# A causal mask moved from TensorE to GpSimd in a fused decoder block, with a reordered start

**Profiler page.** The page is one execution under the profiler, slowest core; times in us unless marked ns, Lnnn a source line. Parts: engine busy times, 40 slices in busy tenths (PEclk is TensorE's granted clock), DMA queues, the critical chain, the costliest instruction groups (busy, mean ns, idle before and its releaser), DMA issues.

```text
span 2807.5 us, 58411 instructions; the slowest of 8 cores (2785.8 to 2807.5 us)
## 1 busy us (share of the span) xinstructions
PE 2622.0 (93%) x19134; PEld 1492.3 (53%) x19360; DVE 1477.1 (53%) x2874; ACT 1406.7 (50%) x2910; POOL 276.1 (10%) x358
## 2 busy tenths in 40 slices
PE   3799999998899999999988999999989999999998
PEld 2366666777444444444444666777664444444443
DVE  4677777778234833233227777777743374222112
ACT  5367667777523854135124766777772264112111
POOL 0000011112210011001000001011121101100100
PEclk8699999999999999999998999999989999999998
DMA  7111041102332797456411114110034348854522
GB/s 163 12 13 28 11 40 17 18 6 32 57 38 39 239 162 120 113 113 109 89 54 13 32 18 40 18 18 6 2 50 61 34 165 174 115 103 97 76 45 83
DMA packets 229001, 184.09 MB, mean 66 GB/s; under 512 B 107818, under 2 KB 198444, under 8 KB 228716
## 3 DMA queue, kind: packets, MB, share of 16 engines
q0 software_dynamic: 199712, 87.05, 25.5%
q1 hardware_dynamic: 29004, 93.29, 10.6%
HBM read 233.52 MB, written 33.55 MB: 95 GB/s over the span
## 4 chain that ended last, share of the span: by engine, by line
PE 85%; DVE 4%; issue 4%; DMA 3%; ACT 3%; SPq 0%; DVEq 0%; ACTq 0%; POOL 0%; POOLq 0%
PE ps L881 21%; PE ps L894 11%; PE ps L797 9%; PE ps L710 8%; PE ps L826 8%; PE ps L759 8%; PE ps L734 6%; PE ps L843 4%; PE ps L766 4%; PE ps L855 2%; DVE pmax L1169 2%; PE ps L713 1%; PE ps L800 1%; DMA qk<-mrow 1%; DMA xin<-x 1%
## 5 line engine op out<-in xcount | busy, mean ns | idle before, releaser
L1169 DVE TENSOR_REDUCE pmax<-ps 128x1 f32<-128x512 f32 (+3 forms) x1280 | 739.6, 607 | 217.0 <-PE ps L797 138.5
L953 ACT ACTIVATE pbf<-ps 128x512 bf16<-128x512 f32 (+1 forms) x1152 | 617.5, 572 | 215.3 <-PE ps L710 152.5
L881 PE MATMUL ps<-reg,wgu 128*128 128x512 bf16 x2756 | 611.6, 380 | 3.8 <-DMA wgu<-w_up 0.6
L797 PE MATMUL ps<-qk,qk 80*128 80x512 bf16 (+3 forms) x1280 | 437.1, 359 | 37.8 <-DVE pmax L1169 18.0
L710 PE MATMUL ps<-qk,qk 82*128 82x256 bf16 (+1 forms) x2304 | 449.9, 272 | 11.4 <-DMA qk<-mrow 11.4
L881 PEld LDWEIGHTS ps<-reg,wgu 128*128 128x128 bf16 x2816 | 275.1, 98 | 329.6 <-issue 10.3
L734 PE MATMUL ps<-vv,pbf 128*128 128x65 bf16 (+1 forms) x4352 | 386.8, 209 | 21.2 <-ACT pbf L953 16.2
L734 PEld LDWEIGHTS ps<-vv,pbf 128*128 128x128 bf16 x4352 | 296.8, 99 | 84.2 <-issue 38.5
L1229 DVE TENSOR_TENSOR actT<-ps,sg 128x512 bf16<-128x512 f32 x176 | 121.8, 692 | 406.2 <-PE ps L881 391.7
L894 PE MATMUL ps<-Wd,actT 128*128 128x512 bf16 x1380 | 313.2, 388 | 6.5 <-DVE actT L1229 4.9
L759 PE MATMUL ps<-reg,wsl 128*128 128x512 bf16 x932 | 281.3, 395 | 25.6 <-DVE ind L1097 8.1
(11 more groups left out here) (104 smaller groups left out, 2470.2 us busy)
## 6 DMA issues: line engine op xcount, KB each, us to landing
xin<-x SPq DMA_DIRECT2D x58, 512.0 KB, 4.3
wgu<-w_gate POOLq DMA_DIRECT2D x44, 512.0 KB, 7.1
wgu<-w_up POOLq DMA_DIRECT2D x44, 512.0 KB, 9.0
x1s<-tst SPq DMA_DIRECT2D x32, 512.0 KB, 3.1
xin<-x1s SPq DMA_DIRECT2D x32, 512.0 KB, 4.8
y<-tst SPq DMA_DIRECT2D x32, 512.0 KB, 3.1
wsl<-w_in POOLq DMA_DIRECT2D x48, 256.0 KB, 6.5
Wd<-w_down POOLq DMA_DIRECT2D x22, 512.0 KB, 10.6
```

Source lines behind the costliest of these rows:

```text
L797: ins = e.matmul(ps[:, bank, 0:k1 - 512 * pc], lhsT=q[0:80, b * 128:(b + 1) * 128], rhs=kx[0:80, 512 * pc:k1], start=True, stop=not diagonal)
L881: ins = e.matmul(ps[:, b0 + up, :], lhsT=wg[:, kc, w0:w0 + 128], rhs=h2T[:, kc, cs], start=(kc == 0), stop=(kc == 7))
L953: e.activation(out=PBF[us % NPB][:, 0:w], in_=ps[:, us % 3, 0:w], func=AF.Exp).then_inc(s_exp, 1)
L1169: e.tensor_reduce(out=pmax[a][:, b, pc:pc + 1], in_=ps[:, bank, 0:nk], axis=AX.X, op=ALU.max).then_inc(s_edve, 1)
```

**Starting point.**

| | us |
|---|---|
| median of 3 runs | 2816.38 (2806.84, 2816.38, 2991.84) |
| profiled execution, its own time | 2809.07 |
| span of its slowest core | 2807.5 |
| TensorE busy in the span | 2622.0 (93%) |
| VectorE, ScalarE, GpSimd busy | 1477.1, 1406.7, 276.1 |
| TensorE busy in the first 110 us | 52.9 |
| TensorE busy, 180 to 530 us (attention) | 332.5 of 350 |
| granted TensorE clock, 30 to 70, 70 to 110, 110 to 180, 180 to 320 us | 0.76, 0.71, 0.82, 1.00 |

**Task.**

```python
h = rms_norm(x, norm_mix_pre_g)
mq, mk, mv, dq, dk, dv, ga, gb = split(h @ w_in)          # w_in: 1024 x 5120
ya = moba_attention(mq, mk, mv)       # own block of 256 keys (causal) + the 3 best past blocks
yb = diff_attention(dq1, dq2, dk1, dk2, dv)   # softmax(q1 k1) - lam * softmax(q2 k2), causal
yb = rms_norm(yb, diff_subln_g) * 0.8
merged = sigmoid(ga) * (ya @ w_branch_a) + sigmoid(gb) * (yb @ w_branch_b)
x = x + rms_norm(merged @ w_out, norm_mix_post_g)
f = (silu(rms_norm(x) @ w_gate) * (rms_norm(x) @ w_up)) @ w_down      # 1024 -> 2816 -> 1024
x = x + rms_norm(f, norm_ffn_post_g)
# both attentions: logits = q.k / 8 - slope * (t_query - t_key), NEG where t_key > t_query
```

**Change tried.**

- The causal matmul behind the scores of a diagonal unit is gone. Instead GpSimd runs one `affine_select` over the two 128x128 diagonal tiles of that unit's probabilities, after the exponential; the product with the values waits for it. The guard passes keep their triangle.
- GpSimd now walks ORDER too, for the selects, the differential outputs, a part of the row maxima and the weight loads, all in one queue.
- Of the row maxima VectorE does the reduction alone; GpSimd negates and splits them.
- For the last group (chunks 112 to 127) VectorE does the squares and the scaling of the differential outputs, in place of ScalarE and GpSimd.
- The constants `ident` and `negtri` load ahead of the gains. TensorE's wait for the first memsets (`s_vv1`) stands at their first users, no longer at the start of a sequence.
- The q and k projections of group 1 may run ahead of the attention, and a projection is chosen by the model only where nothing else that is ready is due (3.0 is added to its rank).

```diff
@@ ORDER
-        plan += spread(qk, 0.5, 35.5)
+        plan += spread(qk, 0.5 if s > 1 else -40.0, 35.5 if s > 1 else 0.0)
...
-            out = [("exp", what)] + ([("fin", u.ch - 2)] if u.first and u.ch >= 2 else [])
+            out = [("prob", what)] + ([("fin", u.ch - 2)] if u.first and u.ch >= 2 else [])
...
+            done["prob", what] = self.after("pool", done["exp", what], 0.7) if u.last else done["exp", what]
...
-        name = min(now, key=lambda f: f[1])[2] if now else min(found)[2]
+        name = min(now, key=lambda f: f[1] + (3.0 if f[2] == "proj" else 0.0))[2] if now else min(found)[2]
@@ TensorE
-            e.wait_ge(s_vv1, 8 * (seq + 1))
             for kind, what in ORDER:
...
-                                       rhs=q[0:82, u.c * 256 + q0:u.c * 256 + q0 + nq], start=True, stop=not u.last)
-                        if u.last:
-                            ins = e.matmul(ps[:, sb, col:col + 128], lhsT=ident[:], rhs=negtri[:],
-                                           start=False, stop=True)
+                                       rhs=q[0:82, u.c * 256 + q0:u.c * 256 + q0 + nq], start=True, stop=True)
...
                     if what < 2:
                         e.wait_ge(s_trc, 16 * seq + 16)
-                    e.wait_ge(s_exp, us + 1)
+                        e.wait_ge(s_vv1, 8 * (seq + 1))
+                    if u.last:
+                        e.wait_ge(s_cau, chs + 1)
+                    else:
+                        e.wait_ge(s_exp, us + 1)
@@ VectorE
-                    e.tensor_reduce(out=rm, in_=pmax[a][:, 8 * b:8 * b + 8, :], axis=AX.X, op=ALU.max).then_inc(s_nm, 1)
-                    e.wait_ge(s_nm, 3 * m + 1)
-                    e.tensor_scalar(out=nmax[a][:, b, 0:8], in0=rm, scalar1=-1.0, scalar2=None,
-                                    op0=ALU.mult).then_inc(s_nm, 1)
-                    e.wait_ge(s_nm, 3 * m + 2)
-                    e.scalar_tensor_tensor(out=nmax[a][:, b, 8:16], in0=rm, scalar=-1.0, in1=nmax[a][:, b, 0:8],
-                                           op0=ALU.mult, op1=ALU.subtract).then_inc(s_nm, 1)
+                    e.tensor_reduce(out=rmax[a][:, 8 * b:8 * b + 8], in_=pmax[a][:, 8 * b:8 * b + 8, :], axis=AX.X,
+                                    op=ALU.max).then_inc(s_rm, 1)
@@ GpSimd
+            for kind, what in ORDER:
+                if kind == "fc" and what < 112:
+                    diff_outputs(seq, what // 16, what % 8)
+                elif kind == "qk" and UNITS[what].last:
+                    us = seq * NU + what
+                    e.wait_ge(s_exp, us + 1)
+                    p2 = PBF[us % NPB][:].rearrange("p (t n) -> p t n", t=2)[:, :, 0:128]
+                    e.affine_select(out=p2, in_=p2, pattern=[[0, 2], [1, 128]], compare_op=ALU.is_ge, fill=0.0,
+                                    base=0, channel_multiplier=-1).then_inc(s_cau, 1)
+                elif kind == "fill" and what[0] == "nm":
...
+                    e.tensor_tensor(out=nmax[a][:, b, 0:8], in0=zeros[:], in1=rm, op=ALU.subtract).then_inc(s_nm, 1)
+                    e.wait_ge(s_nm, 2 * m + 1)
+                    e.tensor_tensor(out=nmax[a][:, b, 8:16], in0=rm, in1=nmax[a][:, b, 0:8],
+                                    op=ALU.add).then_inc(s_nm, 1)
+                elif kind == "fill" and what[0] == "v" and what[2:4] == (3, 7):
+                    g = what[1]
+                    made(e, seq, ("v", g, 3, 0, 0))
+                    if g < 4:
+                        made(e, seq, ("ks", g, 0, 0, 0))
                     if g < 6:
-                        made(e, seq, ("ks", g - 2, 0, 0, 0))
...
+                        group_weights(seq, g + 2)
+                    if g == 3:
+                        e.wait_ge(s_dn, 16 * seq)
+                        merge_weights(0)
+                        merge_weights(1)
+                    elif g == 7:
+                        gate_up_weights(0)
+                        gate_up_weights(1)
@@ SyncE
         load_rows("n", 0, 0)
+        e.dma_start(out=ident[:], in_=c_ident).then_inc(s_const, 16)
+        e.dma_start(out=negtri[:], in_=c_negtri).then_inc(s_const, 16)
         e.dma_start(out=GA[:], in_=g_pre.partition_broadcast(128)).then_inc(s_ga, 16)
-        e.dma_start(out=ident[:], in_=c_ident).then_inc(s_const, 16)
         for k in range(1, 5):
             load_rows("n", 0, k)
-        e.dma_start(out=negtri[:], in_=c_negtri).then_inc(s_const, 16)
```

More of the change, by code:

```diff
@@ L73, in _host_consts @@
         kx[h, 12], kx[h, 13], kx[h, 14], kx[h, 15] = hi, lo, hi, lo
-        kx[h, 16:18] = 1.0
+        kx[h, 16], kx[h, 17] = 1.0, -1.0
         if h < 8:
@@ L287, in place @@
             u = UNITS[what]
-            self.pe = t + sum(columns(nq) + (columns(128) if u.last else 0) for _, _, nq in u.parts)
+            self.pe = t + sum(columns(nq) for _, _, nq in u.parts)
             done["qk", what] = self.pe
@@ L300, in place @@
         elif kind == "fb":
-            done["fb", what] = self.after("act", done["fin", what], 1.57)
+            if what < 112:
+                done["fb", what] = self.after("act", done["fin", what], 1.57)
+            else:
+                done["fb", what] = self.after("act", self.after("dve", done["fin", what], 0.75), 0.65)
         elif kind == "fc":
-            done["fc", what] = self.after("pool", done["fb", what], 1.0)
+            done["fc", what] = self.after(*(("pool", done["fb", what], 1.0) if what < 112 else ("dve", done["fb", what], 0.69)))
         elif kind == "nt":
@@ L306, in place @@
         elif kind == "fill" and what[0] == "nm":
-            done[what] = self.after("dve", 0.0, 0.7)
+            done[what] = self.after("pool", self.after("dve", 0.0, 0.18), 0.6)
         elif kind == "fill":
@@ L463, in build @@
     ln08 = ar.alloc("ln08", [128, 1], F32)
+    zeros = ar.alloc("zeros", [128, 8], F32)
     neglam = ar.alloc("neglam", [128, 1], F32)
@@ L508, in build @@
     dYG = [ar.alloc("dYG", [128, 2, 128], F32) for _ in range(2)]
+    dSQ7 = ar.alloc("dSQ7", [128, 2, 128], BF16)
     dSQ = ar.alloc("dSQ", [128, 2, 128], BF16)
@@ L557, in build @@
     s_ks = sem("gate_weights")
-    s_nm = sem("row_maxima")
+    s_rm = sem("row_maxima")
+    s_nm = sem("row_maxima_split")
     s_md = [[[sem("max_rows_%d_%d_%d" % (i, a, hf)) for hf in range(2)] for a in range(2)] for i in range(2)]
@@ L562, in build @@
     s_exp = sem("probabilities")
+    s_cau = sem("causal_probabilities")
     s_pv = sem("weighted_sums")
@@ L804, in program_pe @@
                     else:
-                        e.wait_ge(s_nm, 3 * (2 * (16 * seq + 2 * g + a) + b + 1))
+                        e.wait_ge(s_nm, 2 * (2 * (16 * seq + 2 * g + a) + b + 1))
                         ins = e.transpose(out=ps[0:16, bank, :].bitcast(BF16)[:, 0:128], in_=nmax[a][:, b, :],
@@ L911, in program_act @@
     def program_act(e):
-        e.wait_ge(s_cset, 3)
+        e.wait_ge(s_cset, 4)
         def norm_scale(seq, k):
@@ L957, in program_act @@
                     e.wait_ge(s_fin, 128 * seq + what + 1)
-                    for t in range(2):
+                    for t in range(2 if what < 112 else 0):
                         e.activation(out=dSQ[:, t, :], in_=dY[:, 2 * c + t, :], func=AF.Square,
@@ L1053, in program_dve @@
         e.memset(ln08[:], float(np.log(0.8))).then_inc(s_cset, 1)
+        e.memset(zeros[:], 0.0).then_inc(s_cset, 1)
         def norm_rows(seq, k):
@@ L1151, in program_dve @@
                     g, a, b = what[1], what[2], what[3]
-                    m = 2 * (16 * seq + 2 * g + a) + b
-                    rm = rmax[a][:, 8 * b:8 * b + 8]
                     emptied(e, seq, ("gr", g, a, 8 * b + 7, 2 * b + 1))
-                    e.tensor_reduce(out=rm, in_=pmax[a][:, 8 * b:8 * b + 8, :], axis=AX.X, op=ALU.max).then_inc(s_nm, 1)
-                    e.wait_ge(s_nm, 3 * m + 1)
-                    e.tensor_scalar(out=nmax[a][:, b, 0:8], in0=rm, scalar1=-1.0, scalar2=None,
-                                    op0=ALU.mult).then_inc(s_nm, 1)
-                    e.wait_ge(s_nm, 3 * m + 2)
-                    e.scalar_tensor_tensor(out=nmax[a][:, b, 8:16], in0=rm, scalar=-1.0, in1=nmax[a][:, b, 0:8],
-                                           op0=ALU.mult, op1=ALU.subtract).then_inc(s_nm, 1)
+                    e.tensor_reduce(out=rmax[a][:, 8 * b:8 * b + 8], in_=pmax[a][:, 8 * b:8 * b + 8, :], axis=AX.X,
+                                    op=ALU.max).then_inc(s_rm, 1)
+                elif kind == "fb" and what >= 112:
+                    c = what % 8
+                    f = 32 * seq + 24 + c
+                    e.wait_ge(s_fin, 128 * seq + what + 1)
+                    e.wait_ge(s_drs, 2 * f - 3)
+                    for t in range(2):
+                        e.scalar_tensor_tensor(out=dSQ7[:, t, :], in0=dY[:, 2 * c + t, :], scalar=1.0,
+                                               in1=dY[:, 2 * c + t, :], op0=ALU.mult, op1=ALU.mult,
```

(42 more changed lines are left out.)

**After the run.** Slower: a run takes 0.9% more time than it did.

The changed kernel takes 2840.48 us (median of 5 runs), before it was 2816.38 us: 1.009 of the time before, with a 95% interval of 1.0064 to 1.0117. So it is 24 us slower, and lies outside the range of 2745 to 2808 us.

What follows compares the result with a forecast made beforehand. The prediction took TensorE to set the pace in the attention stages. Its terms, 29 + 8 + 8 + 16 + 3 − 24 = 40 us, led from 2816 to about 2776 us, range 2745 to 2808 us.

Steps and rivals of the forecast that it cites:

- the term of 16 us for projections moved ahead and held back: Attention ramps and stages: group 1 projections run ahead, and others held back, fill TensorE's short waits; 16 us gained.
- the bursts: GpSimd's queue: weight loads of 0.9 us each, three or eleven in a row, block selects and starve TensorE; 15 us lost.
- matmuls less select: Attention stages: removing 512 causal matmuls from TensorE gains about 29 us, single selects on GpSimd cost 9 us.
- the start: Sequence starts: 8 us from the second sequence's memset wait, and 8 us of the 20.2 us wait for constants.
- Work taken off it there comes off the end: Attention stages: TensorE, busy 93% of the span, sets the pace, so removed TensorE work shortens the kernel.
- The strongest counter-case: Selects over 1.2 us or queued on GpSimd stall TensorE 0.4 us per chunk, 100 us; slower by over 2%: chance 0.06.
- the negation of the maxima on GpSimd: Row maxima: their short operations leave VectorE, whose waits cost TensorE little; 3 us gained.

**Why the prediction was wrong.**

The forecast was 2776 us, 40 us faster; the kernel took 2840 us, 24 us slower. The main cause is GpSimd's bursts of weight loads together with the projections moved ahead. With the loads issued one at a time and the projections of group 1 put back beside group 0, and all else as changed, the kernel took 2797.65 us, 43 us less and 0.9932 of the time before. The select itself is not the cause: with the mask back on TensorE and all else as changed the kernel took 2832.82 us, the same 1.009 of before.

The step that failed is the term of 16 us for projections moved ahead and held back. Moving them ahead cost 18.5 us instead, because TensorE then ran at half clock for longer in group 0, and the forecast had no term for the clock. The other terms were off by less: the bursts 24 us instead of 15, matmuls less select 8 us instead of 20, the start about 5 us instead of 16. These prices come from different kernels and need not add up exactly.

- **The bursts were seen, and under-priced.** The forecast charged 15 us for selects that stand behind rows of load issues of 0.9 us each. Spreading the loads alone gave 24 us (2816.18 us). TensorE waited 7.08 us for one select per sequence, 14 us in all, which is near the charge. What was left out is what the wait does to the clock: the granted clock fell during each stall and stayed low behind it, where group 3 lost 9.7 us in the two sequences, and 0.2 us with the loads spread. The Trainium skill, page "DMA: Bandwidth & Descriptors", section "SWDGE vs HWDGE vs iDMA", says that GpSimd builds the descriptors of its own DMAs in software. The trace agrees: eleven issues filled GpSimd from 359.02 to 368.14 us, and its next instruction came only then.
- **The projections moved ahead were booked as a gain, and were a loss.** This is the step with the wrong sign. Putting them back gave 18.5 us once the loads were spread (2816.18 to 2797.65 us, 1.0002 to 0.9932 of before, clear of noise); on the kernel after it gave 11.5 us by the medians, with overlapping intervals. Their TensorE time did not vanish, it only moved out of group 0. With them gone as well as the mask's matmuls, TensorE was granted half clock for 34.1 to 37.5 us at a stretch, against 20.5 to 23.9 us before, and at another place: no longer where VectorE is the busier engine, but where TensorE was busy 10.00 of 10 us. Put back with the loads spread, they took the clock's loss from 97.9 to 76.8 us, 21.1 us, and the whole span fell by 19.2 us. The prediction counted idle slots at full clock and took no term for the clock, although the page before showed clocks of 0.71 to 0.82 in just that ramp. The slots were also less even than it said: TensorE's idle time was 1.6 to 6.2 us in 70, not 3 to 5.
- **The matmuls were worth little.** The 512 causal matmuls were taken at 29 us, and the select that replaces them at 9 us. With both losses out of the way, the select's kernel took 2797.65 us and the one with the mask on TensorE 2805.53 us: 8 us, and at most 21 us by the intervals. "Work taken off it there comes off the end" failed too. The wait for VectorE to reduce the maxima is longer without the matmuls (31.4 against 14.4 us), but other waits are shorter by as much, so it doesn't account for the loss. The granted clock does for a part: it cost 76.8 us with the select and 67.4 us with the mask on TensorE, so 9.4 of the 29 us went there. Where the rest went stays open. The single selects took 0.41 us each, and TensorE waited for GpSimd's probabilities 13 times in 256, for 6.3 us besides the two stalls.
- **The start was over-priced.** The constants came in time, but the gains now load behind them: VectorE waited 10.2 us for them, and TensorE still stood 15.8 us instead of 20.2 us. In the second sequence the wait of 8.1 us for the memset had hidden one of 5.2 us for the last rows of the sequence before. The prediction took 16 us for both; the two differences together are 7.3 us. In the whole less arrived: with loads and projections put right, group 0 of the first sequence began 5.3 us earlier than before (at 100.0 instead of 105.3 us, mean of the cores), and the stretch up to group 0 of the second was no shorter (746.5 against 746.0 us).
- **The strongest counter-case named the right queue and the wrong place.** It had 0.4 us lost in each of 256 chunks; the loss in that queue was two stalls of 7.08 us and the clock behind them.
- **Holding projections back for idle slots is a gain.** Taken off, it made the kernel 12 us slower (2852.88 us), by the clock in groups 1 and 2 (18.3 us lost against 4.1 us). So of the forecast's one term for both moves, one half was right in its sign.
- **Not tested.** No run takes back the negation of the maxima on GpSimd (put at 3 us), or the last group's squares and scaling on VectorE. VectorE's busy time did not fall with them (1477.1 to 1482.7 us), and TensorE's waits ahead of the passes that use the negated maxima stayed as they were (9.0 and 8.8 us).

What the clock wants is not settled. The Trainium skill, page "TensorE: Matmul & The Clock Gate", section "What's actually happening", says that the throttled state is the default and that activity releases it. The traces agree with that only in part: in group 0 after the change TensorE was busy 10.00 of 10 us in three windows on end, at a granted clock of 0.50 throughout. With the mask back on TensorE and the projections still ahead, the longest stretch was 13.7 us in 11 of 16 cases and 27.3 to 37.5 us in 3, so a small change of the work decides it here. With the select on GpSimd, the three kernels that have the projections ahead show 34.1 us or more in all 48 cases, and the two that have them beside group 0 show 23.9 us in all 32; so taking them out lengthens the stretch. Why it then lasts so long is not shown.

**What to carry to other kernels.**

Before short, urgent work goes to an engine that also issues loads, look at the longest row of issues in its queue, and put the issues singly into its gaps: here that was worth 24 us and needed no other change. Work moved out of a stage of TensorE is not gained if it was what kept the clock up there; compare the granted clock of the stage before and after, and leave out what falls while TensorE stands idle. Here the clock's loss over the span moved with the time when the projections were put back (21.1 us against 19.2 us). And do not price a matmul that is removed by its duration alone: 29 us of matmuls gave 8 us, and 9 us of the difference stood in the granted clock.

**What the runs showed of the hardware.**

- An affine select over 128x256 bf16 in SBUF took 0.41 us on GpSimd, less than a two-operand multiplication over as many elements (0.61 us) and than one load issue of the burst (0.78 to 0.96 us).
- TensorE stayed at half clock for 34.1 to 37.5 us while it was busy 98 to 100% of the stretch. In the kernel after, the length repeats from core to core and from sequence to sequence within 3.4 us, so it belongs to the order of the work more than to chance. It is not always that steady: with the loads spread it was 47.8 us in 2 of 16 cases, in a stretch that began ahead of group 0.
- In a stall of 7.08 us the granted clock fell to half 1.0 to 2.7 us after TensorE stopped, in all 16 cases. Of the 15.2 us that group 3 lost to the clock, 5.4 us lay in the stalls and cost nothing, and 9.7 us behind them, beside 14 us of the stalls themselves.
